# The projection of p: one moving operand of 512 and one of 32, in place of two of 272

**Profiler page.** The page is one execution under the profiler, slowest core; times in us unless marked ns, Lnnn a source line. Parts: engine busy times, 40 slices in busy tenths (PEclk is TensorE's granted clock), DMA queues, the critical chain, the costliest instruction groups (busy, mean ns, idle before and its releaser), DMA issues.

```text
span 1030.5 us, 19288 instructions
## 1 busy us (share of the span) xinstructions
PE 1005.6 (98%) x7845; PEld 960.3 (93%) x7845; DVE 498.5 (48%) x780; ACT 421.1 (41%) x715; POOL 443.8 (43%) x301
## 2 busy tenths in 40 slices
PE   6999999999999999999999999999999999999997
PEld 4986998789999899899999999999999999999997
DVE  5126899588995335423554343333001333334475
ACT  5324233688985343333334322232122223233545
POOL 2423441176787445434532543333444333334440
PEclk9999999999999999999999999999999999999999
DMA  6633365542231344033262422322233232132502
GB/s 189 199 53 82 99 188 174 157 143 63 82 102 39 93 103 103 22 97 91 62 188 84 138 87 83 100 62 77 80 111 102 85 100 66 52 89 60 151 15 88
DMA packets 168751, 101.98 MB, mean 99 GB/s; under 512 B 12626, under 2 KB 160754, under 8 KB 168418
## 3 DMA queue, kind: packets, MB, share of 16 engines
q1 hardware_dynamic: 168674, 100.91, 34.6%
HBM read 93.26 MB, written 7.63 MB: 98 GB/s over the span
## 4 chain that ended last, share of the span: by engine, by line
PE 92%; DVE 2%; DMA 2%; ACT 2%; issue 1%; SPq 0%; POOL 0%; DVEq 0%; ACTq 0%; POOLq 0%
PE psD L1942 81%; PE psX L1890 2%; PE psX L2137 1%; PE psX L2206 1%; PE held L2230 1%; PE held L1890 1%; PE psD L2334 1%; PE psX L2024 1%; DMA x<-x_saved 1%; DMA wraw<-in_w_in 0%; DVE xn L1179 0%; DMA xtok<-in_x_prompt 0%; PE held L2094 0%; PE held L2151 0%; DMA ptok<-in_p_sample 0%
## 5 line engine op out<-in xcount | busy, mean ns | idle before, releaser
L1734 POOL TENSOR_TENSOR wlo<-wraw,whi 128x1024 fp32r<-128x1024 f32 (+4 forms) x216 | 387.9, 1808 | 509.8 <-ACT whi L636 504.7
L1942 PE MATMUL psD<-h_hi,whi 128*128 128x272 f32 (+1 forms) x1584 | 337.3, 294 | 0.6 <-POOL wlo L1734 0.5
L1942 PE MATMUL psD<-h_hi,wlo 128*128 128x272 f32 (+1 forms) x1584 | 328.9, 289 | 0.0
L1942 PE MATMUL psD<-h_lo,whi 128*128 128x272 f32 (+1 forms) x1584 | 328.3, 289 | 0.0
L1942 PEld LDWEIGHTS psD<-h_hi,whi 128*128 128x128 f32 (+1 forms) x1584 | 249.9, 189 | 12.1 <-issue 9.1
L636 ACT CAST whi<-wraw 128x1024 fp32r<-128x1024 f32 (+4 forms) x165 | 154.9, 939 | 239.6 <-PE psD L1942 220.6
L1942 PEld LDWEIGHTS psD<-h_lo,whi 128*128 128x128 f32 (+1 forms) x1584 | 249.7, 189 | 0.0
L1942 PEld LDWEIGHTS psD<-h_hi,wlo 128*128 128x128 f32 (+1 forms) x1584 | 248.5, 189 | 0.0
L1942 PE MATMUL psD<-act_hi,whi 128*128 128x272 f32 x672 | 140.6, 290 | 0.9 <-DVE act_lo L1499 0.5
L1942 PE MATMUL psD<-act_hi,wlo 128*128 128x272 f32 x672 | 139.1, 288 | 0.0
L1942 PE MATMUL psD<-act_lo,whi 128*128 128x272 f32 x672 | 138.6, 288 | 0.0
(11 more groups left out here) (282 smaller groups left out, 1003.8 us busy)
## 6 DMA issues: line engine op xcount, KB each, us to landing
wraw<-in_w_in SPq DMA_DIRECT2D x48, 512.0 KB, 4.5
wraw<-in_w_ffn_gate SPq DMA_DIRECT2D x22, 512.0 KB, 3.8
wraw<-in_w_ffn_up SPq DMA_DIRECT2D x22, 512.0 KB, 3.8
wraw<-in_w_ffn_down SPq DMA_DIRECT2D x16, 384.0 KB, 3.3
wraw<-in_w_ffn_down SPq DMA_DIRECT2D x16, 320.0 KB, 3.2
kpg<-in_cache_k SPq DMA_DIRECT2D x16, 256.0 KB, 3.0
wraw<-in_w_rnn_out SPq DMA_DIRECT2D x8, 512.0 KB, 4.5
wraw<-in_w_o SPq DMA_DIRECT2D x8, 512.0 KB, 6.2
```

The source lines that it names most:

```text
L1734: ins = g_.tensor_tensor(wlo[:, s, r0:r1, 0:cc], wraw[:, s, r0:r1, 0:cc], whi[:, s, r0:r1, 0:cc].bitcast(F32), ALU.subtract)
L1942: ins = te.matmul(psD[0:cc, b0 + half, 0:HT], w[:, s, c, 0:cc], m[:, k0 + c, HT * half:HT * (half + 1)], start=(part == 0 and c == 0 and w ...
```

**Timings so far.**

| what | before |
|---|---|
| time, median of 3 | 1031.71 us |
| span of the profiled execution | 1030.5 us, 19288 instructions |
| TensorE busy (PE) | 1005.6 us, 98% |
| weight loads (PEld) | 960.3 us, 93% |
| chain that ended last: PE | 92%, of it L1942 (the matmuls of `run`) 81% |
| ScalarE busy (ACT) | 421.1 us, 41% |
| GpSimd busy (POOL) | 443.8 us, 43% |

**Task.**

```
x = x + (sigmoid(ga) * A + sigmoid(gb) * B) @ w_o
x = x + SwiGLU(RMSNorm(x))
h3 = RMSNorm(x)
x = x + sigmoid(h3 @ w_ple_gate) * (p @ w_ple_proj)
y = RMSNorm(x)
```

**Modification.** For the operand p alone, the cut between the two matmuls of a product moves from token 272 to token 512. The copy to pp becomes two copies, since the two parts have different widths.

```diff
                     got_tile(act, t)
-                    read_tile(sc.copy(two(pp[:, j0 + i, :]), acc(t)), t)
+                    b0 = 2 * (t % 2)
+                    sc.copy(pp[:, j0 + i, 0:SEQ], psD[:, b0, 0:SEQ])
+                    read_tile(sc.copy(pp[:, j0 + i, SEQ:T], psD[:, b0 + 1, 0:NS]), t)
                     round_weights(n + RING)
...
+            def token_cut(operand):
+
+                return (0, SEQ, T) if operand == "p" else (0, HT, T)
...
                         for half in range(2):
-                            ins = te.matmul(psD[0:cc, b0 + half, 0:HT], w[:, s, c, 0:cc],
-                                            m[:, k0 + c, HT * half:HT * (half + 1)],
+                            c0, c1 = token_cut(operand)[half:half + 2]
+                            ins = te.matmul(psD[0:cc, b0 + half, 0:c1 - c0], w[:, s, c, 0:cc],
+                                            m[:, k0 + c, c0:c1],
                                             start=(part == 0 and c == 0 and w is whi and m is hi),
                                             stop=(part == parts - 1 and c == rc - 1 and w is wlo))
```

**Effect.** Slower: a run takes 0.62% more time than it did.

The changed kernel took 1038.09 us, the median of 3 runs (1037.27 to 1039.90), against 1031.71 us: ratio 1.0062, 95% interval 1.0043 to 1.0082, so 4.4 to 8.5 us slower. In a second set of runs, beside the kernel before on one chip, it took 1036.88 us against 1032.99 us: ratio 1.0042, interval 1.0028 to 1.0056, 3.9 us slower.

What follows compares the result with a forecast made beforehand. TensorE was taken to bound the kernel through the projection: 48 pairs x 82 ns = 3.9 us, all on the path, with the copies adding nothing, on 1031.71 us gave 1035.6 us, range 1033.6 to 1037.0.

Steps and rivals of the forecast that it cites:

- a weight load that nothing covers any more: TensorE's projection: the next load is not hidden behind a short matmul, which then takes about 107 ns.
- the price of a pair: TensorE's projection: about 225 ns long plus 107 ns short, 332 ns, 82 ns more; over 48 pairs 3.9 us.
- the second copy per tile: ScalarE: an estimated 0.2 us more per tile, 1.66 us, below TensorE's new 2.0 us, so it costs nothing.
- The ways to no change: Projection: load ready early or shared weights cheaper; pair near 251 ns, time 1031.8 us; chance within 0.2% 0.12.
- A load for the next long matmul made ready during the long one before: Projection: load ready behind the previous long matmul, so the pair stays near 251 ns and the time is 1031.8 us.
- A load of the rounded type: Projection, in-between case: an fp32r load paced at half of the plain ones gives 40 ns a pair and 1033.7 us.
- the two matmuls share their weights: Projection: shared weights cost less the second time, the pair stays near 251 ns and the time is 1031.8 us.

**Why the direction was right and the time too low.**

**The main cause, and it was foreseen: a weight load that nothing covers any more.** Each matmul of the kernel loads its own weights, and the load of the next one runs behind the present one. Before, two matmuls of 272 columns took 250.5 ns a pair, each long enough to cover a load. With 512 and 32 columns, the load for the next long matmul started at 564.92 us in the trace, just when the short matmul started, and not during the long one before it; 32 columns cover next to nothing of it. The pair took 344.5 ns, 94 ns more, and 48 pairs make 48 x 94 ns = 4.5 us. The traces bear the sum out: from the projection's start to the end of the span the two traces with two of 272 columns took 470.8 us, and the two of the changed kernel 475.3 and 475.4 us. With the long matmul's weights cut to half their columns the pair fell to 290 ns; with the short one's cut instead it stayed at 340 ns; with the short matmuls left out, long followed long at 230 ns. So it is the long one's load, not the short matmul's own load or its streaming, and not the width of the long one. Why the load does not start earlier no run shows.

The Trainium skill, in "TensorE: Matmul & The Clock Gate", section "LDWEIGHTS (loading the stationary operand)", puts the ns of a load at its columns divided by 1.2: 107 ns for 128 columns and 53 for 64. The traces agree on the difference: 64 columns less took 50 to 60 ns off the pair.

**The sum was too small by one term, the price of a pair.** The forecast took 225 ns for the long matmul (213 ns of columns and 12 ns) and 107 ns for the short one, 332 ns a pair and 3.9 us in all. The 107 ns was the pace of sixteen plain fp32 matmuls of 32 columns elsewhere in the kernel, read from starts to a tenth of a us and taken as the whole price of a short matmul between long ones. The loads of these sixteen, read to a hundredth (all sixteen in one row, then the last two), stand 1.56 us / 14 = 111 ns apart:

```profile
320.44 1.86 PEld L2161 LDWEIGHTS psX<-selT,own 128*128 128x128 f32 x16
322.00 0.30 PEld L2161 LDWEIGHTS psX<-selT,own 128*128 128x128 f32 x2
```

Measured, a long one without a short behind it takes 230 ns, and so a short one adds 344.5 - 230 = 115 ns: both terms came out a little larger, together 12 ns a pair, 0.6 us over 48 pairs. The traced effect is so 4.5 us, against the forecast's 3.9. The hand-overs from the sums of squares to the gate, which grew by 0.07 and 0.09 us, are part of it: the load that the last short matmul of a half leaves uncovered falls on the next product, while the first pair of a half, behind a matmul of 272 columns, took 0.26 us only.

**The range left no room for the scatter of the runs, and this step put the time outside.** The forecast's range of 1033.6 to 1037.0 us was laid around the effect, on the 1031.71 us of three runs that lay within 0.44 us; scatter was put at nothing without a reason. Later runs of the unchanged kernel went from 1031.07 to 1033.79 us (24 of them, median 1032.51) and from 1031.22 to 1034.84 us (15, median 1032.99), and the changed kernel's own eight from 1036.68 to 1039.90. Of the 2.5 us between the 1035.6 forecast and the 1038.09 measured, the price of the pairs is 0.6, and some 1.9 us are not of the projection. A trace shows 0.5 us of them, the later start of the projection in the changed kernel's fastest run of the first set (560.20 against 559.69 us); the slower two have no trace, so that the rest is scatter too is inferred, not shown: timed again, five runs beside fifteen of the kernel before, the changed kernel took 3.9 us more, and its 1036.88 us lies inside the forecast's range, just. Which side of the upper bound the median fell on was luck; the effect of 4.5 us was not.

What a trace shows of the scatter comes up ahead of the change: in the eight traces the projection starts anywhere between 558.85 and 561.01 us, though the program up to there does the same work in all of them. Half of that spread stands within the first 34 us. Here are the latest (the cut at token 384) and the earliest (the long matmul's weights cut to 64 channels): the start of the kernel's first product, a pair of it some way in, and the transposes behind it.

```profile
22.36 0.82 PE L1949 MATMUL psD<-h_hi,whi 128*128 128x272 f32 x2 [0.55 <-POOL wlo L1736]
27.95 0.41 PE L1949 MATMUL psD<-h_hi,whi 128*128 128x272 f32 x2
33.97 1.03 PE L1892 MATMUL psX<-ident,xtok 128*128 128x128 f32 x8
```

```profile
22.10 0.82 PE L1952 MATMUL psD<-h_hi,whi 128*128 128x272 f32 x2 [0.55 <-POOL wlo L1736]
25.78 0.41 PE L1952 MATMUL psD<-h_hi,wlo 128*128 128x272 f32 x2
32.79 1.04 PE L1892 MATMUL psX<-ident,xtok 128*128 128x128 f32 x8
```

Both start that product at 453 ns a pair (in the later trace ten pairs from 22.98 to 27.51 us) and end it at 250 (22 pairs from 28.21 to 33.72 us); but the pace changes at about 27.9 us in the one and 25.6 us in the other, and so 0.26 us between them become 1.18. The granted clock reads 1.00 on either side of the change in both traces, so what changes the pace is not shown, and where the other half of the spread arises was not followed.

**ScalarE was read rightly.** The forecast held that the second copy per tile would cost the end nothing, since TensorE's tile would become longer than ScalarE's. With the two copies alone, in halves of 272, the kernel took 1032.39 us against 1032.51 (ratio 0.9989 to 1.0008), and in the changed kernel ScalarE idles 0.45 us before three of the four tiles' copies in each half. Its extra time was smaller than the estimated 0.2 us: 0.05 us from copy to cast.

**The ways to no change did not happen.** A load for the next long matmul made ready during the long one before would have left the pair near 251 ns. A load of the rounded type that takes half of the plain one's 107 ns was forecast to add 40 ns a pair; by the forecast's own terms, 225 + 53 - 250.5, it would be 28 ns and 1033.1 us. Measured were 344.5 ns, 94 more. That the two matmuls share their weights gave nothing back: they are loaded anew for each (7845 loads and 7845 matmuls in either trace).

**What to carry to other kernels.**

Where each matmul loads its own weights, price a sequence matmul by matmul, by the larger of its streaming and the next one's load, and not by the sum of its columns: uneven parts with the same total lose what the long part covers in excess. Here an estimate from streaming at 2.4 GHz with 12 ns on top (the 125 ns of 272 columns less 113) or 111 ns for a load gives 336, 283 and 250 ns for 512 and 32, 384 and 160, and two of 272 columns; they took 344.5, 286 and 250.5 ns. A small effect on a long kernel is better sized by the starts in a trace, step by step, than by a few whole times, and a range for the time must also hold the scatter of the kernel before, which three runs can hide.

**What the runs showed of the hardware that was not expected.**

A matmul's record can start before its weights are in. In the changed kernel the long matmul's record begins about 25 ns after its load's (564.60 against 564.58 us, and that load's record lasts 0.19 us) and then lasts longer. By shape (busy us, mean ns of one), the changed kernel first, then the one with four of six short matmuls left out:

```profile
L1949 PE MATMUL psD<-p_hi,wlo 128*128 128x512 f32 x16 | 7.6, 476 | 0.0
L1949 PE MATMUL psD<-p_hi,wlo 128*128 128x32 f32 x16 | 2.8, 178 | 0.0
```

```profile
L1952 PE MATMUL psD<-p_hi,wlo 128*128 128x512 f32 x16 | 6.3, 392 | 0.0
```

In the second kernel the long matmuls of this product all stand behind another long one, and they take 84 ns less. So the wait for a load shows as a longer matmul, with no idle time in its row, and the short matmul's 178 ns shows none of what it costs. The Trainium skill, in the same page under "Back-to-back issue gap", gives 131 ns for a sustained matmul of 512 columns; here, with rounded fp32 operands and a granted clock of 1.00 (of 2.4 GHz) in that stretch, it was 230 ns, and the measurement decides.
